# Down weights of experts 7 to 23 in one transfer of 4 MB in place of two of 2 MB

## The edit

Down weights of experts 7 to 23 come as one transfer of 4 MB, 32 KB in one run on each partition. SP issues it when `down(q-1, 1)` has used the second unit; the wait that issued the first unit one half earlier is gone. TensorE's `down(q, 0)` waits for the whole of it and `down(q, 1)` for none. In TensorE's code experts 0 to 9 are now written out one by one (before: 0 to 3, and a loop over 4 to 9), and the last loop ends at expert 23 in place of 25.

```
+JOINED_DOWN = range(7, N_EXP - 8)
...
+            def load_down_all(e):
+                rows = expert_w_down[0, bass.ds(e, 1)].rearrange("a (p r) n -> p a (r n)", p=P)
+                sp.dma_start(down_ring[:, :, :].rearrange("p a b -> p (a b)"), rows[:, 0, :]
+                             ).then_inc(down_loaded[0], 16)
...
+            def refill_down_all(q, e):
+                sp.wait_ge(down_used, DOWN_UNITS * q)
+                load_down_all(e)
...
             for q in range(e, e + 5):
                 refill_up_pairs(q + 1, (q + 1) % 2, q + 1, [0])
-                refill_down(q, q)
+                refill_down_all(q, q)
                 refill_up_pairs(q + 1, (q + 1) % 2, q + 1, [1])
...
+            def wait_down(q, c):
+                if c == 0:
+                    pe.wait_ge(down_loaded[0], 16 * q + 16)
+                elif not joined(q, JOINED_DOWN):
+                    pe.wait_ge(down_loaded[c], 16 * single_loads(q, 1, JOINED_DOWN))
...
-            for q in range(EARLY_EXPERT + 2):
+            for q in range(PROJ_FIRST):
                 expert(q, q % 2, q // 2, first=q == 0)
...
-            with pe.Fori(EARLY_EXPERT // 2 + 1, PROJ_FIRST // 2) as i:
-                for j in range(2):
-                    expert(2 * i + j, j, i)
...
-            with pe.Fori((PROJ_FIRST + PROJ_PARTS) // 2, JOINED_UP.stop // 2) as i:
+            with pe.Fori((PROJ_FIRST + PROJ_PARTS) // 2, JOINED_DOWN.stop // 2) as i:
```

More of the change, by code:

```diff
@@ L627, in _ @@
             refill_down(2, 2)
-            with sp.Fori(2, EARLY_LOADS // 2) as i:
+            with sp.Fori(2, JOINED_DOWN.start // 2 + 1) as i:
                 for j in range(2):
@@ L631, in _ @@
                     refill_down(2 * i + j - 1, 2 * i + j - 1)
+            with sp.Fori(JOINED_DOWN.start // 2 + 1, EARLY_LOADS // 2) as i:
+                for j in range(2):
+                    refill_up_pairs(2 * i + j, j, 2 * i + j)
+                    refill_down_all(2 * i + j - 1, 2 * i + j - 1)
             e = EARLY_LOADS
             refill_up_pairs(e, 0, e)
-            refill_down(e - 1, e - 1)
+            refill_down_all(e - 1, e - 1)
             for q in range(e, e + 5):
                 refill_up_pairs(q + 1, (q + 1) % 2, q + 1, [0])
-                refill_down(q, q)
+                refill_down_all(q, q)
                 refill_up_pairs(q + 1, (q + 1) % 2, q + 1, [1])
-            refill_down(e + 5, e + 5)
-            with sp.Fori(EARLY_LOADS // 2 + 3, N_EXP // 2 - 3) as i:
+            refill_down_all(e + 5, e + 5)
+            with sp.Fori(EARLY_LOADS // 2 + 3, JOINED_DOWN.stop // 2) as i:
                 for j in range(2):
                     refill_up_pairs(2 * i + j, j, 2 * i + j)
-                    refill_down(2 * i + j, 2 * i + j)
+                    refill_down_all(2 * i + j, 2 * i + j)
+            for q in range(JOINED_DOWN.stop, N_EXP - 6):
+                refill_up_pairs(q, q % 2, q)
+                refill_down(q, q)
             for q in range(N_EXP - 6, N_EXP - 2):
@@ L665, in _ @@
                             refill_up_pairs(q, j, 2 * i + j)
-                            refill_down(q, 2 * i + j)
+                            refill_down_all(q, 2 * i + j)
                 sp.wait_ge(up_used, UP_UNITS * ROUNDS * N_EXP)
@@ L2079, in down @@
                     pe.wait_ge(last_half_loaded, 16)
-                pe.wait_ge(down_loaded[c], 16 * q + 16)
+                wait_down(q, c)
                 for r in range(DOWN_ROWS):
@@ L2185, in _ @@
                 expert(q, q % 2, q // 2, part=part)
-            with pe.Fori((PROJ_FIRST + PROJ_PARTS) // 2, JOINED_UP.stop // 2) as i:
+            with pe.Fori((PROJ_FIRST + PROJ_PARTS) // 2, JOINED_DOWN.stop // 2) as i:
                 for j in range(2):
                     expert(2 * i + j, j, i)
-            for q in range(JOINED_UP.stop, N_EXP - 1):
+            for q in range(JOINED_DOWN.stop, N_EXP - 1):
                 expert(q, q % 2, q // 2)
```

## What the kernel has to compute

```
gu = xb @ w_up[e] + b_up[e]                      # xb: the rows of the tokens that picked e
x_glu, x_lin = split(gu, 2)
x_glu = minimum(x_glu, 7); x_lin = clip(x_lin, -7, 7)
act = x_glu * sigmoid(1.702 * x_glu) * (x_lin + 1.0)
y = act @ w_down[e] + b_down[e]
out[tok_b] += y * gate_b[:, None]                # gate: softmax over the token's four best logits
```

## The kernel as it stood

| | us |
|---|---|
| median of 3 runs | 1150.79 (1150.56 to 1151.4) |
| span of the profiled execution | 1149.2 |
| median less that span | 1.6 |
| TensorE busy | 1102.3 (96%) |
| VectorE / ScalarE busy | 408.1 / 235.5 |
| share of the chain of waits: PE / DMA | 65% / 31% |
| mean DMA rate over the span | 390 GB/s |

### Profiler output for the unedited kernel

One profiled execution on the slowest core, in us unless ns is written; L12 is line 12 of the kernel. 1 busy time (PEld: TensorE's weight loads), 2 busy tenths in 40 slices (PEclk: granted clock), 3 DMA queues, 4 the chain that ended last, 5 costly groups with the idle time before them and its releaser, 6 DMA issues.

```text
span 1149.2 us, 14066 instructions
## 1 busy us (share of the span) xinstructions
PE 1102.3 (96%) x5779; PEld 526.0 (46%) x5779; DVE 408.1 (36%) x702; ACT 235.5 (20%) x336; POOL 21.1 (2%) x34
## 2 busy tenths in 40 slices
PE   8999999999999999999999999999999999999997
PEld 8999998433333333333333333333333333333236
DVE  6899996322222222222211222222222222222237
ACT  6555464301001010011110010100000000000027
POOL 1200000000000000000000000000000000000011
PEclk9999999999999999999999999999999999999999
DMA  9984589899999999999999999999999999999991
GB/s 295 345 304 148 184 319 377 318 393 427 431 433 427 431 433 428 432 427 432 431 429 429 428 431 432 430 432 427 431 431 432 432 424 428 428 428 427 426 387 58
DMA packets 41399, 447.75 MB, mean 390 GB/s; under 512 B 3475, under 2 KB 3723, under 8 KB 21803
## 3 DMA queue, kind: packets, MB, share of 16 engines
q1 hardware_dynamic: 40356, 444.44, 93.1%
q0 software_dynamic: 672, 1.99, 0.7%
q10 hardware_dynamic: 327, 0.69, 0.2%
HBM read 446.05 MB, written 1.05 MB: 389 GB/s over the span
## 4 chain that ended last, share of the span: by engine, by line
PE 65%; DMA 31%; ACT 2%; SPq 1%; DVE 1%; issue 1%; DVEq 0%; ACTq 0%
PE ps L2042 21%; PE ps L2083 15%; DMA down_ring<-in_expert_w_down_dram 15%; DMA up_ring<-in_expert_w_up_dram 13%; PE ps L1768 6%; PE ps L2096 4%; PE ps L1778 3%; PE ps L1955 3%; DMA up_ring<-in_ple_gate_w_dram 2%; PE ps L1832 2%; PE ps L2201 2%; PE ps L1858 1%; ACT hT L980 1%; PE ps L1837 1%; PE ps L2071 1%; PE ps L2053 1%
## 5 line engine op out<-in xcount | busy, mean ns | idle before, releaser
L2042 PE MATMUL ps<-up_ring,hT 128*64 128x512 f32 x2040 | 449.2, 595 | 13.3 <-DMA up_ring<-in_expert_w_up_dram 12.7
L2042 PEld LDWEIGHTS ps<-up_ring,hT 128*64 128x64 f32 x2040 | 148.8, 137 | 304.5 <-issue 277.1
L2083 PE MATMUL ps<-down_ring,hT 128*64 128x512 f32 x992 | 231.6, 610 | 20.0 <-DMA down_ring<-in_expert_w_down_dram 13.1
L1514 DVE TENSOR_SCALAR extra<-ps 128x512 f32<-128x512 f32 x32 | 22.1, 691 | 510.1 <-PE ps L2053 510.1
L1500 DVE TENSOR_TENSOR x_sb<-x_sb,ps 128x1024 f32<-128x1024 f32 x64 | 78.1, 1221 | 180.1 <-PE ps L2096 173.6
L2083 PEld LDWEIGHTS ps<-down_ring,hT 128*64 128x64 f32 x992 | 68.3, 139 | 159.7 <-issue 140.1
L976 ACT ACTIVATE work<-ps 128x512 f32<-128x512 f32 x31 | 18.5, 596 | 384.5 <-PE ps L2053 384.5
L2096 PE MATMUL ps<-hT,extra 64*128 64x512 f32 x256 | 72.0, 640 | 0.8 <-DVE hT L1549 0.8
L1768 PE MATMUL ps<-h_hi,w_hi 128*128 128x256 f32 x288 | 70.2, 284 | 0.0
L1768 PE MATMUL ps<-h_lo,w_hi 128*128 128x256 f32 x288 | 69.9, 283 | 0.0
L774 ACT ACTIVATE w_hi<-up_ring 128x2048 fp32r<-128x2048 f32 x28 | 53.5, 1914 | 60.1 <-PE ps L1778 31.0
(11 more groups left out here) (315 smaller groups left out, 816.3 us busy)
## 6 DMA issues: line engine op xcount, KB each, us to landing
up_ring<-in_expert_w_up_dram SPq DMA_DIRECT2D x44, 4096.0 KB, 28.0
down_ring<-in_expert_w_down_dram SPq DMA_DIRECT2D x63, 2048.0 KB, 21.2
up_ring<-in_expert_w_up_dram SPq DMA_DIRECT2D x37, 2048.0 KB, 26.9
up_ring<-in_w_in_dram SPq DMA_DIRECT2D x21, 1024.0 KB, 7.3
up_ring<-in_branch_w_dram SPq DMA_DIRECT2D x6, 1024.0 KB, 5.1
up_ring<-in_expert_w_up_dram SPq DMA_DIRECT2D x5, 1024.0 KB, 10.6
up_ring<-in_w_out_dram SPq DMA_DIRECT2D x4, 1024.0 KB, 6.7
up_ring<-in_ple_gate_w_dram SPq DMA_DIRECT2D x4, 1024.0 KB, 25.4
```

What stands on the lines that cost most here:

```text
L2042: ins = nc.tensor.matmul(ps[64 * g:64 * g + 64, GLU + side, :], xe[:, j, k % 4, k // 4, :], gated_columns(w, side, g), start=(k == 0), sto ...
L2083: last = nc.tensor.matmul(ps[64 * g:64 * g + 64, Y, :], actT[:, r, c, :], down_units[:, c, D * r + 512 * g:D * r + 512 * (g + 1)], start=( ...
```

## A guess before measuring

The prediction took the DMA queue to bound the kernel. Joins -1.1, code +0.5, two gaps of +1.2 each and a half clock of +1.7 made +3.5 us, on 1150.8 giving 1154.3 us, range 1150.0 to 1156.4.

## On the chip

Change in run time: +0.24%.

The changed kernel takes 1153.97 us (median of 11 runs, 1152.24 to 1155.88) against 1150.79 (11 runs). The ratio is 1.0024, 95% interval 1.0017 to 1.0031: it is slower by 3.2 us. The profiled execution took 1152.33 us with a span of 1150.6, so it is one of the quickest of the eleven, 1.4 us over the span before. What the median execution had there, no profile shows.

The account below looks back on a forecast made before the run.

Parts of the forecast that it names:

- The bound: Whole kernel: the DMA queue sets the end; late TensorE costs nothing unless the queue runs dry, then the gap in full.
- Term 1: Down transfers of experts 7 to 23: each join saves 0.065 us in a full queue, seventeen save 1.1 us.
- Term 2: TensorE's written-out code: six more instruction loads, 0.8 us for one that counts, +0.5 us taken, bounds 0 and 4.8.
- Term 3: Later down issue and TensorE start: the queue runs dry at experts 16 and 21, a gap of 1.2 us each.
- The half clock: TensorE's down half after waits at experts 15 (chance 0.35) and 20 (0.65): issue put off, gap lengthened by 1.7 us.
- these cases: Both gaps, half clock at none of the two places 1152.6 (0.15), at one 1154.3 (0.34), at both 1156.0 (0.16).
- Rival (a): At the two places the queue never runs dry, decided by a restart under 1.3 us: 1150.2 us, chance 0.25.
- Rival (b): Joining down loads saves a fixed cost in the full queue; mild form 0.2 each, 1147.9 us, chance 0.05.
- Rival (c): Instruction loads hit the slowest DMA engine, 4 of 6: 3.2 in place of 0.5, 1157.0 us, chance 0.05.

Follow-up runs that it names:

- late_issue: Changed kernel's code layout, down weights in 2 MB units, both issued behind the second wait, TensorE starting on unit 0 as before: 1151.59 us.
- late_start: Changed kernel's code layout, down weights in 2 MB units issued as before, but TensorE's first half waits for both: 1151.71 us.
- up_units: Kernel before with up weights of experts 4 to 25 in 88 units of 2 MB instead of 44 transfers of 4 MB: 1154.22 us, ratio 1.0029.
- layout_only: Changed kernel's code layout, but all down weights in two 2 MB units, issued and waited for as in the kernel before: 1151.57 us.
- written_out: Changed kernel with TensorE's experts 14 to 23 written out as well: 1157.71 us.
- section 1: Four kernels with the changed kernel's code layout and 2 MB down units, differing in SP's issue and TensorE's first wait: 1151.57, 1151.59, 1151.71 and 1156.16 us.
- late_both: Changed kernel's code layout and waits, but 2 MB down units: both issued one half later, TensorE's first half waiting for both: 1156.16 us, ratio 1.0045.
- filled_waits: written_out with 12 transposes ahead of TensorE's wait for down weights at experts 14, 15 and 20: 1155.33 us.
- joined_compact: Kernel before with down weights of experts 4 to 25 joined, no expert written out more: 1153.77 us, ratio 1.0025.
- tokens_last: Changed kernel with the second part of the way back to tokens behind the second down half for joined experts: 1151.85 us, ratio 1.0011.
- split_two: written_out with down weights of experts 16 and 21 in two 2 MB units, the first issued one half earlier and waited for by the first half: 1155.54 us.

## Afterwards

### Why the prediction was right

Forecast were 1154.3 us and a loss of 3.5 us; measured were 1153.97 and 3.2. By its steps:

**The bound.** DMA, with TensorE's lateness free as long as the queue is full. late_issue and late_start show it from both sides: TensorE 4.7 us later costs nothing, SP's issue later costs nothing, within the 1.8 us that their intervals leave.

**Term 1, -1.1.** The size holds: 0.065 for a join was read from two cycles, up_units gives 0.075, and the changed kernel's landings 0.08. For 17 it makes -1.3.

**Term 2, +0.5.** layout_only measured +0.6, but with an interval of the ratio from 0.9996 to 1.0014 it proves no more than that it is under 1.6. The four instruction loads between 352 and 490 us are there, and two more behind 900. The landings of the profiled executions show that the small net sum is partly luck. Of the six new loads two count in layout_only, 0.9 us each (experts 9 and 25), and in the changed kernel they count 0.7 and 1.2. Against that stand loads that both kernels have: in the kernel before they delay a landing by 0.6, 0.8, 0.6 and 0.8 (experts 3, 13, 15 and 30), in layout_only by 0.3 or less at each of these. The price of 0.8 for one that counts was right; that most of the old ones count nothing was right as well, but four did, where the earlier trace rows shows one. (The share of 0.2% in the first line of the earlier trace rows is that of a longer stretch; for 240 to 352 us it is 0.3%, and the count of 5 that the term uses is right.) That the two sides would nearly cancel was not forecast. With eight loads more the profile of written_out loses 2.7 us at two of them.

**Term 3, the two holes of 1.2.** Right in place, cause and size. The profile has 8.4 from landing to issue and 12.1 and 12.2 from issue to landing, so 8.4 + 12.1 - 19.4 = 1.1 each. That it takes the two waits together is shown by the tables of section 1, and so is the place: the loss of late_both falls where the order in SP's program changes. That the way from landing to issue sets the holes is shown by filled_waits and the rows of joined_compact for longer ways; for a shorter one tokens_last shows it by its median, but not at the second place of its profile. Between the holes, at expert 17 and on, the queue stayed full, as forecast: 29.1 us an expert. TensorE's waits came out close as well: 1.06 at expert 15, behind a half clock at expert 14, where 0.6 was said, and 2.60 at expert 20, where 2.8 was.

**The half clock, +1.7 at one of the places.** Both the profiled run (no half clock there, 1152.33, against 1152.6 for that case) and the median (1153.97 against 1154.3) fall where these cases put them. filled_waits and the joined_compact rows show the mechanism. Which of the runs had one where, only a profile would tell; that the median run had exactly one is argued from the sums, not seen. The profiles of the eight kernels in which TensorE waits for the whole of down at experts 15 and 20, with nothing in the wait, have a half clock at expert 15 in two (written_out, joined_compact) and at expert 20 in three (late_both, written_out, split_two); the chances given were 0.35 and 0.65. The same wait of 2.6 us at expert 20 was followed by one in split_two and not in the changed kernel. That the median came within 0.3 us of the forecast is more than such a term can promise, and in that part luck.

**The sum for the profiled execution** is then -1.3 for the joins, +1.1 +1.1 for the holes, and 1.4 - 0.9 = +0.5 left for the code, by subtraction and not by a measurement of its own. The forecast of that case was +1.8, measured +1.4 in span.

Rival (a) had its point at a restart under 1.3; the restart was 2.4. Rival (b)'s price of 0.2 for a join is excluded by up_units; its 1147.9 had also left out the two gaps, which it does not remove. Rival (c), four of six loads that count, did not happen here (two did), but written_out and split_two show that it is a real way to lose.

An issue of SP's into an empty queue shows 2.4 to 2.5 us on top of the bytes; in a full queue a transfer less saves 0.075, as up_units has it. The fixed cost of about 2.0 us that the Trainium skill (DMA: Bandwidth & Descriptors, section Anatomy of one DMA) gives is for the GpSimd path, which no run here uses for weights; it lies 0.4 to 0.5 below.

### What to carry to other kernels

In this kernel, where a full queue is the bound, a transfer of 4 MB in place of two of 2 MB was worth only 0.08 us, and it moved two waits: the issue to the end of the last use, and the first use to the last byte. In a like case, add up landing, work to the issue and restart, and compare with the bytes that stand between two loads into the same buffer, at the place in the issue order where these are fewest. A busy engine that looks like the bound tells nothing of that (TensorE was at 1.00 through both holes), and a clock that halves after a wait belongs to the work in the sum, 1.7 us here. Code written out costs queue time as well: about 1 us for each instruction load that delays a landing.

### What I had not expected

An instruction load can cost more than the 0.8 us that I had taken. In the changed kernel one falls at 909 to 910 us. Around it down unit 1 of expert 24 lands at 905.7 (issued at 887.14, 18.6 us to landing) and pair 0 of 25 at 916.6 (issued at 887.51, 29.1 us). They are 10.9 apart where 9.7 are usual: this one load cost 1.2 us.

My first reading was that a hole costs more than its own length later: that in a long full queue most of the 16 engines run ahead of the slowest and absorb a load, and that a dry queue sets them all level, so that the next load hits a slowest engine whichever it takes. The first half of this is in the trace. By the semaphore counts, the 16 shares of the transfer that lands at 670.4 arrive over 3.8 us, and those of the next one, at 681.2, over 0.5. In the kernel before it is 3.8 us at both places.

The second half does not hold as a rule. The same load, at 908 to 911 us, costs 0.9 in layout_only, 0.7 in late_issue and 0.8 in late_start, none of which had a hole, so most of the 1.2 has nothing to do with one. In tokens_last it costs nothing, behind two holes. In split_two a load at 691.6 costs 1.4 us with no hole before it. It is likely that what decides is which engine the load takes and how far behind that one is, but no run here was made to test it.
